# Gate/up weight sums of a layer's first half written to DRAM and loaded again in its second half

## The chip, the cores and the metric

The kernel runs on the 8 cores of one Trainium2 chip. Each core computes one element of the batch (2048 tokens) on its own; the cores exchange nothing. The metric is the time on the device of the slowest core, in microseconds (us). Median of three runs before the change: 2495.53 us (2494.45 to 2496.19). The engines are called TensorE (PE in the profile; its weight loads are PEld), VectorE (DVE), ScalarE (ACT), GpSimd (POOL) and SyncE (SP).

## The reference

Four layers; per layer and token, on the residual stream x (1024 wide):

```python
proj = x @ w_in[l]                          # five column groups
mix  = concat(short_gated_conv, multiscale_pool, chunked_sgu) @ w_o[l]
h    = layer_norm(ALPHA * x + mix)
gu   = h @ w_gate_up[l]                     # 1024 -> 2 x 2816
g, u = gu[..., :2816], gu[..., 2816:]
x    = layer_norm(ALPHA * h + (silu(g) * u) @ w_down[l])
```

Inputs and weights are float32. The change concerns `h @ w_gate_up[l]` alone.

## The kernel before, in words

A layer has a mixer stage (four groups of 512 tokens), an output projection (`out_tile`, 16 token tiles of 128) and the feed-forward part. The feed-forward part runs over two halves of the tokens (h = 0, 1; 1024 tokens each), called first and second half here. Each half runs over two slabs of the hidden width (`SLABS`: 12 and 10 tiles of 128 columns); a slab is a row of groups, one for each tile m, and then `down`, the second matrix product over 8 token tiles.

A group (`plain_blocks`, `summed_blocks`) computes 128 gate and 128 up columns for the 1024 tokens with seven block products instead of eight, in the way of Strassen and Winograd. The weight tile has four blocks of 4 x 128 columns: gate and up, each for the first and the second half of the 1024 inputs. Three of the seven products need sums of blocks, which stand in a separate tile, and two need differences, which overwrite two blocks of the weight tile in place. The token side has such sums too (`token_sums`, tile BX). The results are put together by VectorE, ScalarE and GpSimd out of PSUM (`sum_21`, `sum_12`, `sum_11`, `part_22`, `copy_u`, `copy_v`, `copy_w`, `sum_22`) and end in `product_1` and `product_2`, which free two of the PSUM banks that the group after the next takes.

Weights come by a fixed sequence of 77 loads a layer (`LOADS`) into 8 slots W of 128 x 2048 bf16 (512 KB); GpSimd issues them on its DMA queue, which converts float32 to bf16. `loads_to(k)` issues loads up to number k; each waits (`used_up`) until the last reader of the slot's former content is done, and GpSimd does nothing else meanwhile. In a half, positions 0 to 11 are gate/up tiles, then 6 down tiles, 10 gate/up tiles, 5 down tiles. The loop of a slab on GpSimd is: `sum_22` of group m, then `loads_to`.

VectorE makes the weight sums, for each group of both halves: `weight_sums_1` (lines 743 and 744) writes the three sums to `VW[:, g % 3]`, a buffer of three tiles of 128 x 1536 bf16 (384 KB each), after it has waited for the weight tile and for the end of group g-3; `weight_sums_2` (line 750) makes the two differences in place. It does so two groups ahead of TensorE, between its other work on the groups, in an order written out by hand; the tiles at the head of a slab are done during the down phase before it (12 and 13) and crammed into the first groups (14 and 15: variable `late`). TensorE waits on `v_wsum` before a group.

SP's program holds the DMA transpositions of the normalised tokens (`transpose_tile`, 16 after each norm, 128 x 1024 bf16 each), each after ScalarE's cast of the tile. Tiles 0 to 7 of the first norm are transposed before the first half, 8 to 15 during the down phase of the first half's first slab; ahead of tile 15 stand two loads of the next norm's parameters (`norm_params`, 512 KB each, line 1099; the transposition is line 1120). All of SP's DMAs are in the profile's queue q1 (hardware_dynamic), GpSimd's in q0 (software_dynamic).

Of the kernel before, what the change touches and what calls it, by code (L numbers as in the profile page):

```python
# [7 lines left out]
BF16 = mybir.dt.bfloat16  # L8
# [89 lines left out]
def build_program():  # L98
# [19 lines left out]
    c_flag_d = dr("c_flag", [128, 1]).ap()  # L118
    out_d = dr("out", [SEQ, D], F32, "ExternalOutput").ap()

    with ExitStack() as es:
# [48 lines left out]

        d_x = [sem(f"d_x{i}") for i in range(NT)]
# [28 lines left out]
        def used_up(k):  # L200

            l, pos = divmod(k, LOADS)
            if pos < 7:
                c, j = CHUNKS[2 * pos + 1]
                if c == "p":
                    return m_p, pair(l, 3, j) + 1
                return {"xa": m_xa, "gc": m_gc, "gb": m_gb, "u": m_u}[c], triple(l, 3, j) + 1
            if pos < 11:
                return m_out, otile(l, 15, 1) + 1
            h, p = divmod(pos - 11, 33)  # L210
            if p < 12:
                return m_fu2, group(l, h, p) + 1
            if p < 18:
                return m_out, dtile(l, h, 0, 7, 1) + 1
            if p < 28:
                return m_fu2, group(l, h, p - 6) + 1
            return m_out, dtile(l, h, 1, 7, 1) + 1

# [19 lines left out]
        def tensor_program(e):  # L238
# [86 lines left out]
            def plain_blocks(l, h, m):  # L325
# [4 lines left out]
                e.wait_ge(v_wsum, g + 1)  # L330
# [9 lines left out]
            def summed_blocks(l, h, m):  # L340
# [5 lines left out]
                ou, ov = PS[where[("fu", g)]], PS[where[("fv", g)]]  # L346
                if m == 0:
                    e.wait_ge(v_bsum, 2 * (2 * l + h) + 2)
# [227 lines left out]
        def vector_program(e):  # L576
# [156 lines left out]
            def weight_sums_1(l, h, m):  # L733
# [5 lines left out]
                if g >= 3:  # L739
                    e.wait_ge(m_fu2, g - 3 + 1)  # L740
                b = w[:].rearrange("p (b n) -> p b n", n=512)
# [4 lines left out]
            def weight_sums_2(l, h, m):  # L746

                e.wait_ge(v_wread, 2 * group(l, h, m) + 2)
# [46 lines left out]
            for l in range(DEPTH):  # L795
# [71 lines left out]
                for h in range(2):  # L867
                    for s, (m0, nm) in enumerate(SLABS):
                        for m in range(m0, m0 + nm):
# [4 lines left out]
                            if m != late - 1 and m < m0 + nm - 2:  # L874
                                weight_sums_1(l, h, m + 2 if m != late else m + 1)
                            if m == late:
                                weight_sums_2(l, h, m + 1)
# [3 lines left out]
                            if m != late and m != late - 1 and m < m0 + nm - 2:  # L881
# [5 lines left out]
                            if m == late:  # L887
# [6 lines left out]
                        for i in range(8):  # L894
# [17 lines left out]
                            if i in (5, 6):  # L912
                                if s == 0:
                                    weight_sums_1(l, h, 12 + i - 5)
                                    weight_sums_2(l, h, 12 + i - 5)
                                elif h == 0:
                                    weight_sums_1(l, 1, i - 5)
                                    weight_sums_2(l, 1, i - 5)
# [7 lines left out]
        def gpsimd_program(e):  # L926
            issued = [0]

            def loads_to(k):

                while issued[0] < min(k, LOADS * DEPTH):
# [6 lines left out]
                    else:  # L938
                        p = (pos - 11) % 33
                        src = w_gu_d[l, p] if p < 12 else w_dn_d[l, p - 12] if p < 18 else w_gu_d[l, p - 6] if p < 28 else w_dn_d[l, p - 22]  # L940
                    if k0 >= SLOTS:
                        e.wait_ge(*used_up(k0 - SLOTS))
                    e.dma_start(out=W[k0 % SLOTS][:], in_=src).then_inc(d_w[k0 % SLOTS], 16)  # L943
                    issued[0] += 1

# [91 lines left out]
            for l in range(DEPTH):  # L1037
# [34 lines left out]
                for h in range(2):  # L1072
                    f0 = base + 11 + 33 * h
                    for s, (m0, nm) in enumerate(SLABS):
                        loads_to(f0 + (8, 26)[s])
                        for m in range(m0, m0 + nm):
                            sum_22(group(l, h, m))
                            if h == 0 and m == 0:
                                rstd(l, 0, 15)
                            loads_to(f0 + m + (9 if s == 0 else 15))  # L1080
# [7 lines left out]
                        else:  # L1088
                            loads_to(f0 + 36)
# [6 lines left out]
        def sync_program(e):  # L1096
# [24 lines left out]

            for l in range(DEPTH):
                for i in range(NT):
                    if i == 15:
                        e.wait_ge(v_beta, norm(l, 0, 15) + 1)
                        norm_params(l, 1)
                    transpose_tile(l, 0, i)
                if l + 1 < DEPTH:
# [59 lines left out]
```

## Time and profile before

| | before |
|---|---|
| median of three runs | 2495.53 us |
| the profiled execution | 2494.8 us |
| its span (slowest core, core 7) | 2493.3 us |
| VectorE, ScalarE, GpSimd busy | 2025.5, 973.9, 730.7 us |
| DMA queue q0 (GpSimd) | 168.28 MB, 40.8% of 16 engines |
| DMA queue q1 (SP) | 53.58 MB, 10.0% of 16 engines |
| HBM read, written | 348.83 MB, 8.39 MB |

The span runs from the first to the last instruction of the slowest core; the execution's own time lies a little above it. Busy times are sums over the whole span, in stages with different limits. Line numbers (L743) are those of the kernel file before the change. A DMA's "us to landing" runs from its issue to the completion of its last packet. Layer 1, from which most rows are taken, has its first half from about 834 to 1043 us and its second from 1043 to 1256 us.

### The profile page before, as it was taken

The page shows a single profiled execution, that of the slowest core. Times are in us where ns is not written, and L with a number is a line of the kernel's source. Part 1 is how long each engine was busy: PE and PEld are TensorE (multiplying, and loading weights), DVE is VectorE, ACT ScalarE, POOL GpSimd, SP SyncE. Part 2 cuts the span into 40 slices and gives each one's busy share as a digit, 9 for nine tenths or more (in the row PEclk, how much of TensorE's full clock was granted, in tenths as well). Part 3 has the DMA queues.
Part 4 walks back from the last instruction along what each step waited for, and adds up shares of the span by engine and source line. Part 5 has one row for each costly group of instructions (what it writes and reads, how often), then busy time and mean ns, then how long its engine had stood idle before and what let it go on. Part 6 is the DMA issues. An engine that isn't in the chain of part 4 may idle for free.

```text
span 2493.3 us, 40058 instructions; the slowest of 8 cores (2489.4 to 2493.3 us)
## 1 busy us (share of the span) xinstructions
PE 2414.7 (97%) x11616; PEld 1101.4 (44%) x11616; DVE 2025.5 (81%) x3273; ACT 973.9 (39%) x1616; POOL 730.7 (29%) x991
## 2 busy tenths in 40 slices
PE   7999999999999999999999999999999999999998
PEld 3444444444444444444444444444444444444443
DVE  5879787877888978787788887878878888787887
ACT  3444333424434433343434442433344444243233
POOL 5432322312442222221254222322125413122221
PEclk9999999999999999999999999999999999999999
DMA  8245572756415558365530554845643156474472
GB/s 196 50 73 89 91 133 50 122 88 108 68 26 81 91 89 136 56 117 95 93 64 26 94 93 78 144 66 100 114 77 56 40 81 103 76 144 77 96 138 80
DMA packets 174451, 224.42 MB, mean 90 GB/s; under 512 B 126736, under 2 KB 126864, under 8 KB 174240
## 3 DMA queue, kind: packets, MB, share of 16 engines
q0 software_dynamic: 48768, 168.28, 40.8%
q1 hardware_dynamic: 125472, 53.58, 10.0%
q8 instruction: 101, 1.65, 0.3%
q14 instruction: 110, 0.90, 0.1%
HBM read 348.83 MB, written 8.39 MB: 143 GB/s over the span
## 4 chain that ended last, share of the span: by engine, by line
PE 76%; DVE 8%; issue 7%; POOL 5%; DMA 2%; ACT 2%; DVEq 0%; POOLq 0%; ACTq 0%; SPq 0%
PE P L322 39%; PE P L367 21%; PE P L317 7%; PE P L280 7%; POOL SM L980 2%; DVE X L714 1%; POOL VR L973 1%; DMA W<-w_chunks 1%; PE P L268 1%; DVE VW L743 1%; DVE VW L744 1%; DVE X L687 1%; DVE X L708 1%; POOL TR L1010 1%; PE P L300 1%
## 5 line engine op out<-in xcount | busy, mean ns | idle before, releaser
L367 PE MATMUL P<-W,BIG 128*128 128x512 bf16 x2816 | 610.4, 379 | 0.0
L367 PEld LDWEIGHTS P<-W,BIG 128*128 128x128 bf16 x2816 | 275.5, 98 | 332.3
L280 PE MATMUL P<-XT,W 128*128 128x512 bf16 x1792 | 407.9, 383 | 9.1 <-DVE BIG L658 6.1
L687 DVE SCALAR_TENSOR_TENSOR X<-X,P 128x1024 f32<-128x1024 f32 x192 | 234.0, 1219 | 156.3 <-PE P L367 137.8
L322 PE MATMUL P<-TR,W 128*128 128x512 bf16 x1408 | 332.6, 379 | 11.4 <-DVE VR L756 11.4
L322 PE MATMUL P<-XT,W 128*128 128x512 bf16 x1408 | 332.6, 379 | 7.3 <-DVE X L687 7.3
L322 PE MATMUL P<-XT,VW 128*128 128x512 bf16 x1408 | 331.3, 379 | 2.1 <-DVE W L750 2.1
L469 ACT ACTIVATE ER<-X,MV 128x1024 bf16<-128x1024 f32 x128 | 146.9, 1148 | 318.7 <-DVE MV L695 318.7
L280 PEld LDWEIGHTS P<-XT,W 128*128 128x128 bf16 x1792 | 173.2, 99 | 221.2 <-issue 22.3
L1020 POOL TENSOR_TENSOR ER<-ER 128x512 f32<-128x512 f32 x88 | 112.9, 1283 | 380.0 <-DVE ER L771 380.0
L317 PE MATMUL P<-W,BIG 128*128 128x512 bf16 x1024 | 221.7, 379 | 0.9 <-DMA W<-w_o_t 0.7
L322 PEld LDWEIGHTS P<-TR,W 128*128 128x128 bf16 x1408 | 137.2, 98 | 179.4 <-issue 15.3
L480 ACT ACTIVATE XB<-X 128x1024 bf16<-128x1024 f32 x112 | 117.6, 1050 | 252.8 <-DVE X L714 252.8
L1020 POOL TENSOR_TENSOR ER<-VR,ER 128x512 f32<-128x512 f32 x88 | 111.0, 1262 | 357.2 <-DVE ER L771 357.2
L322 PEld LDWEIGHTS P<-XT,W 128*128 128x128 bf16 x1408 | 137.5, 98 | 174.3 <-issue 9.1
L490 ACT ACTIVATE VR<-P 128x512 f32<-128x512 f32 x176 | 104.8, 595 | 275.4 <-PE P L322 275.4
L322 PEld LDWEIGHTS P<-XT,VW 128*128 128x128 bf16 x1408 | 137.2, 98 | 170.0 <-issue 5.8
L502 ACT ACTIVATE ER<-P 128x512 f32<-128x512 f32 x176 | 105.1, 597 | 265.7 <-PE P L322 265.7
L1015 POOL TENSOR_TENSOR MV<-MV,CNH 128x1 f32<-128x1 f32 x128 | 75.8, 592 | 449.3 <-DVE MV L701 449.3
L756 DVE TENSOR_TENSOR VR<-P,VR 128x512 f32<-128x512 f32 x176 | 121.5, 691 | 105.2 <-PE P L322 91.5
L943 POOL DMA_DIRECT2D W<-w_gu_t x176 | 97.5, 559 | 325.1 <-PE P L367 249.8
L322 PE MATMUL P<-TR,VW 128*128 128x512 bf16 x704 | 180.6, 379 | 10.9 <-ACT VR L496 10.9
(89 smaller groups left out, 3123.4 us busy)
## 6 DMA issues: line engine op xcount, KB each, us to landing
W<-w_gu_t POOLq DMA_DIRECT2D x176, 512.0 KB, 12.2
W<-w_dn_t POOLq DMA_DIRECT2D x88, 512.0 KB, 5.2
W<-w_chunks POOLq DMA_DIRECT2D x28, 512.0 KB, 10.3
W<-w_o_t POOLq DMA_DIRECT2D x16, 512.0 KB, 10.2
out<-X SPq DMA_DIRECT2D x16, 512.0 KB, 2.7
X<-x SPq DMA_DIRECT2D x14, 512.0 KB, 5.3
GBUF<-ln_g SPq DMA_DIRECT2D x8, 512.0 KB, 9.7
BBUF<-ln_b SPq DMA_DIRECT2D x8, 512.0 KB, 12.5
```

Source lines behind the costliest of these rows:

```text
L280: r = e.matmul(o[:], lhsT=w[:, half, k, :], rhs=XT[:, k, n * 512:(n + 1) * 512], start=(k == 0), stop=(k == 7))
L317: r = e.matmul(o[:], lhsT=MIX[:, k, i * 128:(i + 1) * 128], rhs=w[:, k % 2, nh * 512:(nh + 1) * 512], start=(k == 0), stop=(k == 7))
L322: r = e.matmul(o[:], lhsT=lhs[:, k, :], rhs=rhs(k), start=(first and k == 0), stop=(k == 3), skip_group_check=not first)
L367: r = e.matmul(o[:], lhsT=ACT_[:, k, i * 128:(i + 1) * 128], rhs=ws[k // 2][:, k % 2, nh * 512:(nh + 1) * 512], start=(k == 0), stop=(k == ...
L469: e.activation(out=SQ, in_=X[:, i, :], func=AF.Square, bias=MV[:, k % 32, 2:3], accum_out=MV[:, k % 32, 3:4]).then_inc(a_sq, 1)
L480: e.activation(out=XB[k % 3][:], in_=X[:, i, :], func=AF.Copy).then_inc(a_cast, 1)
L490: e.activation(out=FU[g % 2], in_=PS[where[("fu", g)]][:], func=AF.Copy).then_inc(a_fu, 1)
L502: e.activation(out=FW[g % 2], in_=PS[where[("fv", g)]][:], func=AF.Copy).then_inc(a_fw, 1)
L687: e.scalar_tensor_tensor(out=X[:, i, :], in0=X[:, i, :], scalar=alpha, in1=PP[b // 2][:], op0=ALU.mult, op1=ALU.add, accum_out=None if kn ...
L756: e.tensor_tensor(out=FU[g % 2], in0=PS[where[("fx", g)]][:], in1=FU[g % 2], op=ALU.add).then_inc(v_c21, 1)
L943: e.dma_start(out=W[k0 % SLOTS][:], in_=src).then_inc(d_w[k0 % SLOTS], 16)
L1020: e.tensor_tensor(out=FW[g % 2], in0=FV[g % 2], in1=FW[g % 2], op=ALU.subtract).then_inc(g_c22, 1)
```

## The change

In the first half VectorE makes sums and differences as before. SP then writes both tiles of a group to DRAM (`keep_sums`): the sums tile (384 KB) to `sums_v` and the weight tile with its two differences (512 KB) to `sums_w`, both bf16. In SP's program the writes of tiles 0 to 11 stand ahead of the transposition of token tile 8, tile 12 ahead of that of token tile 14, tile 13 ahead of the norm parameters and the transposition of token tile 15, and tiles 14 to 21 behind it. Three semaphores `d_st`, taken in turn, count the writes.

`sums_kept` waits for a tile's two writes. It is called by VectorE ahead of `weight_sums_1` for tile m (for the write of tile m-3, whose buffer is overwritten), by GpSimd ahead of the reload of a slot that held a first half's gate/up tile, and by GpSimd ahead of each load of a kept tile.

In the second half VectorE makes no weight sums. GpSimd loads the modified weight tiles in place of the float32 ones, in the same positions, and the sums tiles by `load_sums`: tiles 0 to 2 after the last group of the first half, tile m+3 after `sum_22` of group m. TensorE waits for these loads (`d_sl`, `d_w`) instead of `v_wsum`.

```diff
@@ -116,6 +116,8 @@
     c_pinv_d = dr("c_pinv", [128, 2, 16]).ap()
     c_pinvw_d = dr("c_pinvw", [128, 2]).ap()
     c_flag_d = dr("c_flag", [128, 1]).ap()
+    sums_w_d = dr("sums_w", [NFF, 128, 2048], BF16, "Internal").ap()
+    sums_v_d = dr("sums_v", [NFF, 128, 1536], BF16, "Internal").ap()
     out_d = dr("out", [SEQ, D], F32, "ExternalOutput").ap()
 
     with ExitStack() as es:
@@ -168,6 +170,8 @@
         BX = TR[:, 0:3072].bitcast(BF16).rearrange("p (j k t) -> p j k t", j=3, t=512)
 
 
+        d_st = [sem(f"d_st{r}") for r in range(3)]
+        d_sl = [sem(f"d_sl{r}") for r in range(3)]
         d_x = [sem(f"d_x{i}") for i in range(NT)]
         d_id, d_const, d_par, d_bt, d_mask, d_wsp, d_gb, d_wp, d_out = (sem(n) for n in ("d_id", "d_const", "d_par", "d_bt", "d_mask", "d_wsp", "d_gb", "d_wp", "d_out"))
         d_w = [sem(f"d_w{r}") for r in range(SLOTS)]
@@ -216,6 +220,14 @@
                 return m_fu2, group(l, h, p - 6) + 1
             return m_out, dtile(l, h, 1, 7, 1) + 1
 
+        def summed(l, m):
+
+            return NFF * l + m
+
+        def sums_kept(e, l, m):
+
+            e.wait_ge(d_st[summed(l, m) % 3], 32 * (summed(l, m) // 3 + 1))
+
         def transposed(e, q):
 
             for p in range(max(NT, q - 2), q + 1):
@@ -327,7 +339,10 @@
                 g = group(l, h, m)
                 c0 = 1024 * h
                 s = VW[:, g % 3, :].rearrange("p (b k n) -> p b k n", b=3, n=128)
-                e.wait_ge(v_wsum, g + 1)
+                if h == 0:
+                    e.wait_ge(v_wsum, summed(l, m) + 1)
+                else:
+                    e.wait_ge(d_sl[summed(l, m) % 3], 16 * (summed(l, m) // 3 + 1))
                 if m == 0:
                     transposed(e, xtile(l, 0, 8 * h + 7))
                 ou = bank(("fu", g), v_t22, g + 1)
@@ -344,6 +359,8 @@
                 w = W[slot(l, gload(h, m))][:].rearrange("p (b k n) -> p b k n", b=4, n=128)
                 s = VW[:, g % 3, :].rearrange("p (b k n) -> p b k n", b=3, n=128)
                 ou, ov = PS[where[("fu", g)]], PS[where[("fv", g)]]
+                if h == 1:
+                    e.wait_ge(d_w[slot(l, gload(h, m))], loaded(l, gload(h, m)))
                 if m == 0:
                     e.wait_ge(v_bsum, 2 * (2 * l + h) + 2)
                 ox, oy = PS[where[("fx", g)]], PS[where[("fy", g)]]
@@ -738,6 +755,8 @@
                 e.wait_ge(d_w[slot(l, pos)], loaded(l, pos))
                 if g >= 3:
                     e.wait_ge(m_fu2, g - 3 + 1)
+                if m >= 3:
+                    sums_kept(e, l, m - 3)
                 b = w[:].rearrange("p (b n) -> p b n", n=512)
                 s = VW[:, g % 3, :].rearrange("p (b n) -> p b n", n=512)
                 e.tensor_tensor(out=s[:, 0:2, :], in0=bass.AP(w, 0, [[2048, 128], [1024, 2], [1, 512]]), in1=b[:, 3, :].unsqueeze(1).to_broadcast([128, 2, 512]), op=ALU.add).then_inc(v_wread, 1)
@@ -745,7 +764,7 @@
 
             def weight_sums_2(l, h, m):
 
-                e.wait_ge(v_wread, 2 * group(l, h, m) + 2)
+                e.wait_ge(v_wread, 2 * summed(l, m) + 2)
                 w = W[slot(l, gload(h, m))]
                 e.tensor_tensor(out=bass.AP(w, 512, [[2048, 128], [512, 2], [1, 512]]), in0=bass.AP(w, 512, [[2048, 128], [-512, 2], [1, 512]]),
                                 in1=bass.AP(w, 1536, [[2048, 128], [-512, 2], [1, 512]]), op=ALU.subtract).then_inc(v_wsum, 1)
@@ -871,20 +890,20 @@
                             sum_21(g)
                             sum_12(g)
                             late = m0 + 1 if s == 1 else m0 - 1
-                            if m != late - 1 and m < m0 + nm - 2:
+                            if h == 0 and m != late - 1 and m < m0 + nm - 2:
                                 weight_sums_1(l, h, m + 2 if m != late else m + 1)
-                            if m == late:
+                            if h == 0 and m == late:
                                 weight_sums_2(l, h, m + 1)
                             if m > m0:
                                 product_1(l, h, m - 1)
                                 product_2(l, h, m - 1)
-                            if m != late and m != late - 1 and m < m0 + nm - 2:
+                            if h == 0 and m != late and m != late - 1 and m < m0 + nm - 2:
                                 weight_sums_2(l, h, m + 2 if m != late else m + 1)
                             sum_11(g)
                             if h == 0 and m == 0:
                                 variance(l, 0, 15)
                             part_22(g)
-                            if m == late:
+                            if h == 0 and m == late:
                                 weight_sums_1(l, h, m + 2)
                                 weight_sums_2(l, h, m + 2)
                         product_1(l, h, m0 + nm - 1)
@@ -909,13 +928,9 @@
                                     gamma(l, 1, t - 1)
                                 if h == 1 and i >= 2:
                                     beta(l, 1, t - 2)
-                            if i in (5, 6):
-                                if s == 0:
-                                    weight_sums_1(l, h, 12 + i - 5)
-                                    weight_sums_2(l, h, 12 + i - 5)
-                                elif h == 0:
-                                    weight_sums_1(l, 1, i - 5)
-                                    weight_sums_2(l, 1, i - 5)
+                            if s == 0 and h == 0 and i in (5, 6):
+                                weight_sums_1(l, 0, 12 + i - 5)
+                                weight_sums_2(l, 0, 12 + i - 5)
                         if s == 1 and h == 0:
                             variance(l, 1, 7)
             variance(DEPTH - 1, 1, 15)
@@ -937,11 +952,28 @@
                         src = w_o_d[l, pos - 7]
                     else:
                         p = (pos - 11) % 33
-                        src = w_gu_d[l, p] if p < 12 else w_dn_d[l, p - 12] if p < 18 else w_gu_d[l, p - 6] if p < 28 else w_dn_d[l, p - 22]
+                        m = p if p < 12 else p - 6 if 18 <= p < 28 else None
+                        if m is None:
+                            src = w_dn_d[l, p - 12] if p < 18 else w_dn_d[l, p - 22]
+                        elif pos < 44:
+                            src = w_gu_d[l, m]
+                        else:
+                            sums_kept(e, l, m)
+                            src = sums_w_d[m]
                     if k0 >= SLOTS:
                         e.wait_ge(*used_up(k0 - SLOTS))
+                        lu, pu = divmod(k0 - SLOTS, LOADS)
+                        if 11 <= pu < 23 or 29 <= pu < 39:
+                            sums_kept(e, lu, pu - 11 if pu < 23 else pu - 17)
                     e.dma_start(out=W[k0 % SLOTS][:], in_=src).then_inc(d_w[k0 % SLOTS], 16)
                     issued[0] += 1
+
+            def load_sums(l, m):
+                e.wait_ge(m_fu2, group(l, 1, m) - 2)
+                sums_kept(e, l, m)
+                if m < 3:
+                    sums_kept(e, l, 19 + m)
+                e.dma_start(out=VW[:, group(l, 1, m) % 3, :], in_=sums_v_d[m]).then_inc(d_sl[summed(l, m) % 3], 16)
 
             def value_weights(l):
                 if l > 0:
@@ -1077,6 +1109,8 @@
                             sum_22(group(l, h, m))
                             if h == 0 and m == 0:
                                 rstd(l, 0, 15)
+                            if h == 1 and m + 3 < NFF:
+                                load_sums(l, m + 3)
                             loads_to(f0 + m + (9 if s == 0 else 15))
                         if s == 0:
                             loads_to(f0 + 20)
@@ -1086,6 +1120,9 @@
                                 column_params(l + 1)
                                 spatial_params(l + 1)
                         else:
+                            if h == 0:
+                                for m in range(3):
+                                    load_sums(l, m)
                             loads_to(f0 + 36)
                             if h == 1 and l + 1 < DEPTH:
                                 value_weights(l + 1)
@@ -1119,12 +1156,26 @@
                 e.wait_ge(a_cast, k + 1)
                 e.dma_start_transpose(out=XT[:, :, i * 128:(i + 1) * 128], in_=XB[k % 3][:]).then_inc(d_t[k % 3], 16)
 
+            def keep_sums(l, m):
+                e.wait_ge(v_wsum, summed(l, m) + 1)
+                r = summed(l, m) % 3
+                e.dma_start(out=sums_v_d[m], in_=VW[:, group(l, 0, m) % 3, :]).then_inc(d_st[r], 16)
+                e.dma_start(out=sums_w_d[m], in_=W[slot(l, gload(0, m))][:]).then_inc(d_st[r], 16)
+
             for l in range(DEPTH):
                 for i in range(NT):
+                    if i == 8:
+                        for m in range(12):
+                            keep_sums(l, m)
+                    if i == 14:
+                        keep_sums(l, 12)
                     if i == 15:
+                        keep_sums(l, 13)
                         e.wait_ge(v_beta, norm(l, 0, 15) + 1)
                         norm_params(l, 1)
                     transpose_tile(l, 0, i)
+                for m in range(14, NFF):
+                    keep_sums(l, m)
                 if l + 1 < DEPTH:
                     for i in range(NT):
                         if i == 15:
```

## Rows read from the trace of the kernel before

**Rows 1.** Page, busy us of an engine, share of the span, instructions.

```profile
PE 2414.7 (97%) x11616; PEld 1101.4 (44%) x11616; DVE 2025.5 (81%) x3273; ACT 973.9 (39%) x1616; POOL 730.7 (29%) x991
```

**Rows 2.** Stretches: us, busy PE, PEld, DVE, ACT, POOL, PEclk, DMA share, GB/s.

```profile
946.00:1008.00 62.00, 58.76 (x272) 26.21 (x271) 50.67 (x82) 28.18 (x50) 18.36 (x22) 1.00 0.87 145
...
1158.00:1221.00 63.00, 59.77 (x276) 26.61 (x275) 51.66 (x83) 28.19 (x50) 18.96 (x23) 1.00 0.80 128
```

**Rows 3.** TensorE's waits, 1158 to 1221: total us, times, longest.

```profile
PE P L322 <- DVE VR L756: 1.4, 1, 1.4
PE P L322 <- DVE W L750: 0.3, 1, 0.3
```

**Rows 4.** Timeline of VectorE, 957 to 972: start us, us, instruction.

```profile
957.29 0.69 DVE L750 TENSOR_TENSOR W<-W 128x1024 bf16<-128x1024 bf16 x1
...
970.26 0.68 DVE L743 TENSOR_TENSOR VW<-W 128x1024 bf16<-128x1024 bf16 x1
970.86 0.42 DVE L744 TENSOR_TENSOR VW<-W 128x512 bf16<-128x512 bf16 x1
...
971.79 0.68 DVE L782 TENSOR_TENSOR BIG<-P,ER 128x512 bf16<-128x512 f32 x1
```

**Rows 5.** Timeline of GpSimd and TensorE in the second half, 1060 to 1075.

```profile
1069.66 1.26 POOL L1020 TENSOR_TENSOR ER<-ER 128x512 f32<-128x512 f32 x1 [3.95 <-DVE ER L771]
...
1072.91 1.89 PE L322 MATMUL P<-XT,VW 128*128 128x512 bf16 x8
```

**Rows 6.** DMA issue at 1010.6: queue, count, KB, us to landing.

```profile
W<-w_gu_t POOLq DMA_DIRECT2D x1, 512.0 KB, 5.2
```

**Rows 7.** DMA queues, 2480 to 2493: packets, MB, share of 16 engines.

```profile
q1 hardware_dynamic: 596, 2.11, 40.3%
```

**Rows 8.** DMA queues, 836 to 859.6.

```profile
q0 software_dynamic: 1014, 3.70, 96.9%
```

**Rows 9.** Timeline of SP's queue, 930 to 962.

```profile
948.29 2.40 SPq L1120 DMA_TRANSPOSE XT<-XB  x1
```

**Rows 10.** DMA queues, 960.5 to 978.5, and the issue at 948.29.

```profile
q0 software_dynamic: 777, 2.82, 93.1%
q1 hardware_dynamic: 767, 0.26, 16.5%
...
XT<-XB SPq DMA_TRANSPOSE x1, 35.9
```

**Rows 11.** Timeline of GpSimd at 962, and that issue's us to landing.

```profile
962.26 0.58 POOL L943 DMA_DIRECT2D W<-w_gu_t  x1
...
W<-w_gu_t POOLq DMA_DIRECT2D x1, 512.0 KB, 16.3
```

**Rows 12.** DMA issues of the whole span: transpositions, median us to landing.

```profile
XT<-XB SPq DMA_TRANSPOSE x112, 3.1
```

**Rows 13.** Timeline of TensorE, 971.5 to 973.9.

```profile
973.62 0.59 PE L322 MATMUL P<-XT,W 128*128 128x512 bf16 x2
```

**Rows 14.** Layer 3: weight load m = 21, its landing, VectorE's sums of 17.

```profile
2190.95 0.58 POOL L943 DMA_DIRECT2D W<-w_gu_t  x1
...
W<-w_gu_t POOLq DMA_DIRECT2D x1, 512.0 KB, 14.1
...
2198.94 0.68 DVE L743 TENSOR_TENSOR VW<-W 128x1024 bf16<-128x1024 bf16 x1
```

**Rows 15.** Stretches after two waits of TensorE at a layer's start.

```profile
1274.60:1278.00 3.40, 3.40 (x10) 1.16 (x9) 2.28 (x7) 0.87 (x2) 1.78 (x6) 0.50 1.05 148
657.00:663.60 6.60, 5.65 (x14) 2.12 (x15) 4.92 (x11) 2.30 (x4) 3.91 (x8) 0.50 1.07 153
```

**Rows 16.** Timeline of VectorE in slab 0, 837 to 871.

```profile
837.30 0.69 DVE L750 TENSOR_TENSOR W<-W 128x1024 bf16<-128x1024 bf16 x1
...
870.71 0.68 DVE L743 TENSOR_TENSOR VW<-W 128x1024 bf16<-128x1024 bf16 x1
```

**Rows 17.** DMA queues, 950 to 960.5.

```profile
q1 hardware_dynamic: 254, 0.97, 34.2%
```

## The prediction

> **What bounds the kernel now.** I read the page's busy shares first: TensorE is busy 97% of the span [rows 1]. All that can be won lies in its idle time, 2493.3 - 2414.7 = 79 us, so the question is where it idles in the stretches that the change touches, and what could make it idle more. Then the stretches of a layer, taken for layer 1: in the second slab of a half TensorE is busy 58.8 of 62 us (first half of the tokens) and 59.8 of 63 us (second half) at the full granted clock, while the DMA engines are 0.87 and 0.80 busy [rows 2]. Then the waits of TensorE in the second half's second slab: 1.4 us for VectorE's L756 and 0.3 us for its weight difference L750 [rows 3]; the rest of the 3.2 us idle there is for others. The reader should see there that VectorE's weight sums, 1.8 us a group (0.68 + 0.42 + 0.69 us, [rows 4]), are nearly everywhere hidden under TensorE's 6.04 us a group, and cost it only 1.7 us once a half, where the sums of three tiles are crammed together. Last, because the change adds 81 MB of writes (88 x 0.917 MB) on SP's DMA queue, I looked at what stands in that queue when the new DMAs reach it. That view decides.
>
> **What the change takes away.** In each layer's second half VectorE makes no sums: 22 groups x 1.8 us x 4 layers is 157 us of VectorE, of which TensorE waits for 0.3 + 1.4 = 1.7 us a layer [rows 3]. Gain: 4 x 1.7 = 6.8 us. The rest of the 157 us is time in which VectorE is idle instead. Were all of the 3.2 us to go, it would be 13 us; nothing more is to be gained in that stretch.
>
> **What it adds in the second half.** GpSimd issues 22 loads of 384 KB a layer, 19 of them each behind a sum_22. For group m+3 the buffer is free when group m is done, and sum_22 of that group ends at 1070.92; the next group's products start at 1072.91, and those that use the new tile one period later, at 1078.95 [rows 5]. That is 8.0 us, and without the sums ahead of it on VectorE the sum_22 comes up to 1.8 us earlier. A lone 512 KB load lands 5.2 us after its issue [rows 6], and its place in the queue costs it one weight tile, 3.2 us at the pace worked out below from float32 sources; the new weight tiles are read as bf16, half the bytes. So it lands in time, with 1 us to spare at the old pace. At the head of a slab five or six weight tiles are ahead of it; at the old 3.2 us each they would make it up to 6 us late in each of 8 slabs (48 us), at the 1.3 us that a 512 KB store takes (below) not at all. I take 0, by the store, whose packets need no conversion either. What GpSimd waits for there was written half a layer ago.
>
> **What it adds in the first half.** Each group's sums tile and modified weight tile, 896 KB, are written by SP on the hardware queue. The price: the last output stores move 2.11 MB in 40.3% of 16 engines x 13 us = 83.8 us of engine time [rows 7]; so 0.524 MB take 1.3 us on 16 engines and the 0.917 MB 2.28 us. Between 836 and 859.6 the weight loads take 0.969 x 16 x 23.6 = 366 us of engine time for 3.70 MB [rows 8], 3.24 us a tile, 0.405 us for each of its 8 packets on an engine. The lone load's 5.2 us less 3.2 leaves 2 us for start and end.
>
> *Where the write is late.* VectorE's weight_sums_1 of tile m now waits for the write of tile m-3, and GpSimd's reload of that tile's slot waits for it too. In slab 1 the first of these that matters is the write of tile 14. Its sums are ready at 957.98 [rows 4]. But SP's queue then holds the transposition of token tile 15, issued at 948.29 [rows 9] behind the two norm parameter loads, and this lands 35.9 us after its issue, at 984.2 [rows 10]. The reason is in the packets of 960.5 to 978.5: 777 on the load queue, 767 on SP's [rows 10]. The engines take one packet of each queue in turn, so a transposition of small packets (1024 of 256 B) is paced by weight packets of 0.4 us as long as the load queue has a backlog. A queue's own packets go in the order of issue, as I read it; so the write of tile 14 waits for the transposition to end.
>
> When does that end? The last weight tile of the slab that can still be issued is m = 21, at 962.26, landing 16.3 us later at 978.56 [rows 11]; the down tiles behind it need the slot of tile 14 and so the very write. With no load left the rest of the transposition (a quarter) runs alone: a whole one lands in 3.1 us at the median [rows 12], so 0.5 us. Then the write's 2.28 us: 981.3. VectorE wants to start the sums of tile 17 at 970.26 [rows 4]: 11.1 us late. Queued behind them on VectorE are the products of group 14 (end 972.47, [rows 4]), which free the PSUM banks that TensorE takes at 973.62 [rows 13]; slack 1.15 us. sum_22 on GpSimd waits behind the blocked reload, for the same write, and comes no later. Against the slack stands the write of tile 13, which goes out just ahead of the parameter loads and delays the load burst by about half of its 2.28 us; the two cancel. Layer 3: 2190.95 + 14.1 + 2.8 - 2198.94 = 8.9 us [rows 14]; layers 0 and 2 repeat the pattern and count as layer 1. Sum: 3 x 11.1 + 8.9 = 42 us. Bounds: below, 0, if the write passes the transposition; above, the whole time to 984.2 + 2.3, 16 us a layer. I take the worked one.
>
> *The clock.* After TensorE's wait near 1274 the granted clock is 0.50 for 3.4 us, and near 657 for 6.6 us [rows 15]; a wait of 1.4 us left it at 1.00 [rows 2, 3]. Half speed for 3.4 to 6.6 us costs 1.7 to 3.3 us. A stall of 11 us should fall under the first kind or a longer one; I take 2 a layer, 8 us, with 0 and 13 us as ends.
>
> *Slab 0.* Here the loads are backlogged until about 860. In turn with them, 16 packets per engine of a write last 16 x 0.405 + 2.28 = 8.8 us, longer than a group. Tile 2's sums end at 837.99 [rows 16]; from 840 on the writes of 2, 3, 4 and 5 end at 848.8, 857.6, 866.3 and 875.1 if the backlog lasts. Tile 8's sums, at 870.71 [rows 16], would be 4.4 us late, 3.2 past a slack like that above; but the backlog of some eight tiles (26 us, plus three writes, from 836 to 869) runs out about then, and with one load as partner tile 5 is written by 871.8. So 0 to 3 us a layer; I take 1, 4 us in all.
>
> **Sum.** -6.8 + 42 + 8 + 4 = +47 us on the profiled execution's 2494.8 us: 2542 us. The median of the runs, 2495.53, is 0.7 us above that execution, which changes nothing here.
>
> A row and a rule disagree at one place. The packets of the two queues alternate one for one [rows 10]. The Trainium skill (DMA: Bandwidth & Descriptors, Queues, rings and completion order) says that an engine drains a whole packet of about 9 to 17 descriptors from one ring before it turns to the next. By that rule the transposition's 64 descriptors on an engine would need four to eight turns, an estimated 3 us instead of 20, and the sum would lose its 42 and 8, as in rival 1; the 35.9 us of the row speak for the measured alternation.
>
> **Rivals.**
> 1. *The write does not queue behind the transposition*, or the transposition ends soon. For it: SP's DMAs are separate transfers, and half of the transpositions land within 3.1 us [rows 12]. Against: the 35.9 us here, at a place that every first half repeats. Without the wait the write of tile 14, ready at 958, lands near 969 (2.0 of start and end, 8.8 in turn with loads), before 970.26. Then -6.8 + 4: 2492 us, and 2488 without the term of slab 0. This is the other side; it decides at a landing of tile 14's write before 971.4.
> 2. *The DMA engines themselves are too slow for the added bytes.* For it: 0.87 busy before [rows 2], and SP's DMAs took 34.2% of 16 engines for 0.97 MB in 950 to 960.5 [rows 17], by which a write of 0.917 MB costs 3.4 us, with a load's 3.24 that is 6.6 us a group, over the 6.04. Over 20 groups 0.6 us each is up to 12 us a layer; less 2 for what overlaps the terms above, 10 a layer: 2542 + 40 = 2582 us. Late sums tiles at the slab heads of the second half would come out at a like time (48 at most). Against: a load that issues alone lands in 5.2 us [rows 6], so the queue does run empty.
>
> **How the numbers follow.** Forecast 0.68, rival 1 0.16, rival 2 0.16. The forecast's own range: 9 to 14 us of stall and clock a layer in the mean, slab 0 from 0 to 12, gain 7 to 13, so 2520 to 2565. The stated range, 2510 to 2585, adds a stall half as long below and rival 2 above, and leaves out rival 1. A difference under 0.2%, 5 us, can't be told from none: rival 1 falls 0.10 on faster and 0.06 on same; slower has the rest, 0.84.
>
> **What would show it.** In each of the four first halves, some 28 us into the second slab: one TensorE gap of 8 to 13 us, released through VectorE's product, behind a VectorE wait in weight_sums_1 that a DMA of the sums ended; the transposition of tile 15 still landing over 25 us after issue, the writes landing right behind it; the granted clock at 0.50 for some us after the gap. In the second half's second slab the 1.4 and 0.3 us gone. Wrong: no such gap (rival 1), or gaps spread over the groups of both slabs, or waits of TensorE for the sums tiles (rival 2).

## The result, and the profile after

The changed kernel takes 2584.99 us at the median of four runs (2577.44 to 2602.02), against 2495.53 before: ratio 1.037 (95% interval 1.032 to 1.042). Here and below, runs in which the cores of one die were granted a visibly lower clock are left out of times and ratios. The kernel is slower, as forecast; but 2542 was forecast, the median lies at the very end of the range (2510 to 2585), and by the ratio, 2495.53 x 1.0367 = 2587, the time is just over it. The loss was 90 us where 47 had been worked out. The profiled execution took 2577.4 us; its rows follow.

The page of the changed kernel: busy us of the engines, then the two DMA queues (packets, MB, share of 16 engines).

```profile
PE 2430.6 (94%) x11616; PEld 1103.7 (43%) x11616; DVE 1883.8 (73%) x3009; ACT 972.6 (38%) x1616; POOL 778.3 (30%) x1079
...
q0 software_dynamic: 55808, 202.89, 37.8%
q1 hardware_dynamic: 150816, 134.33, 19.1%
```

VectorE has lost 142 us of work against [rows 1], and TensorE's share fell from 97 to 94%. TensorE's waits over the whole span, and VectorE's for the writes and for the weight loads (total us, times, longest):

```profile
PE P L334 <- DVE BIG L801: 69.5, 13, 13.4
...
PE P L334 <- DVE VR L775: 6.9, 4, 2.6
...
PE P L384 <- DMA W<-w_dn_t: 3.8, 3, 2.5
```

```profile
DVE VW L762 <- DMA sums_w<-W: 83.9, 16, 14.2
...
DVE VW L762 <- DMA W<-w_gu_t: 3.4, 2, 2.1
```

L801 is `product_2`, the old L782; it was no cause of a TensorE wait before. VectorE stands at L762, the first instruction of `weight_sums_1`, until a write of `keep_sums` has landed, and the products behind it keep the PSUM banks from TensorE; it hardly ever stands there for a weight load. Timelines of VectorE in layer 1 and of TensorE in the first halves of all four layers (start us, us, instruction, in brackets the idle time before it and what ended it), and of SP's queue in layer 1 with the us to landing of its DMAs:

```profile
1010.64 0.69 DVE L762 TENSOR_TENSOR VW<-W 128x1024 bf16<-128x1024 bf16 x1 [13.19 <-DMA sums_w<-W]
...
379.25 0.59 PE L334 MATMUL P<-XT,W 128*128 128x512 bf16 x1 [10.71 <-DVE BIG L801]
1013.02 0.59 PE L334 MATMUL P<-XT,W 128*128 128x512 bf16 x1 [12.12 <-DVE BIG L801]
1649.40 0.58 PE L334 MATMUL P<-XT,W 128*128 128x512 bf16 x1 [12.37 <-DVE BIG L801]
2284.43 0.58 PE L334 MATMUL P<-XT,W 128*128 128x512 bf16 x1 [13.37 <-DVE BIG L801]
```

```profile
975.48 2.39 SPq L1157 DMA_TRANSPOSE XT<-XB  x1
...
986.13 3.10 SPq L1163 DMA_DIRECT2D sums_w<-W  x1
...
XT<-XB SPq DMA_TRANSPOSE x1, 30.6
...
sums_w<-W SPq DMA_DIRECT2D x1, 512.0 KB, 24.4
```

These answer to [rows 4, 9, 10 and 13]: one gap in each first half, where it was expected. The transposition of token tile 15, issued at 975.5, lands 30.6 us later, at 1006.1, and the write of tile 14 behind it at 1010.6, 24.4 us after its issue. The four gaps are 48.6 us; the other 20.9 of L801's 69.5 us are in slab 0, but for 0.5.

Stretches of the changed kernel (us, busy PE, PEld, DVE, ACT, POOL, PEclk, DMA share, GB/s): slab 0 of layer 1, and the half-clock stretch around the gap of layer 1; then the DMA queues of the first stretch.

```profile
862.00:902.00 40.00, 34.14 (x150) 14.78 (x149) 29.13 (x49) 14.95 (x28) 9.11 (x10) 0.96 1.03 237
1006.20:1016.30 10.10, 3.28 (x8) 1.20 (x9) 4.82 (x8) 1.67 (x3) 1.79 (x2) 0.50 1.06 259
```

```profile
q0 software_dynamic: 1124, 4.08, 64.6%
q1 hardware_dynamic: 1670, 5.32, 37.9%
```

In slab 0 the DMA engines have hardly a free moment up to 902 (a share of 1.03: packets overlap a little). The forecast had seen the backlog end near 869, which is 888 here, as layer 1 begins 19.2 us later. In the gap of layer 1 the granted clock falls to 0.50, that is from 2.4 to 1.2 GHz, some five us after TensorE's last matmul and stays there for 3.3 us of TensorE work after the gap.

And the cores, which differed by under 4 us before:

```profile
core 0: 2575.7 us, clock 0.983
core 1: 2540.2 us, clock 0.989
core 2: 2574.7 us, clock 0.983
core 3: 2551.5 us, clock 0.986
core 4: 2558.7 us, clock 0.984
core 5: 2575.9 us, clock 0.984
core 6: 2575.3 us, clock 0.983
core 7: 2550.8 us, clock 0.985
```

Of each pair of neighbours (0 and 1, 2 and 3, and so on) one is 17 to 36 us slower.

### The profile page after: what moved, and what is told of

It reads as the page before. It is cut to its first block, busy times and chain, and to the rows that moved or that the text cites. A ratio compares the mean times of both kernels' runs of the same rounds, so it can differ in the third digit from the quotient of the medians.

```text
span 2575.9 us, 40410 instructions; the slowest of 8 cores (2540.2 to 2575.9 us)
## 1 busy us (share of the span) xinstructions
PE 2430.6 (94%) x11616; PEld 1103.7 (43%) x11616; DVE 1883.8 (73%) x3009; ACT 972.6 (38%) x1616; POOL 778.3 (30%) x1079
## 4 chain that ended last, share of the span: by engine, by line
PE 69%; DMA 11%; DVE 7%; issue 6%; POOL 5%; ACT 2%; DVEq 0%; SPq 0%; POOLq 0%; ACTq 0%
PE P L334 31%; PE P L384 22%; DMA sums_w<-W 8%; PE P L329 8%; PE P L292 7%; POOL SM L1012 2%; DMA W<-w_dn_t 1%; POOL VR L1005 1%; DVE X L731 1%; DMA W<-w_chunks 1%; PE P L280 1%; POOL TR L1042 1%; DVE VW L762 1%; PE P L312 1%; DVE SM L599 1%
## 5 line engine op out<-in xcount | busy, mean ns | idle before, releaser
L334 PE MATMUL P<-XT,W 128*128 128x512 bf16 x1408 | 344.4, 389 | 76.7 <-DVE BIG L801 69.5
L775 DVE TENSOR_TENSOR VR<-P,VR 128x512 f32<-128x512 f32 x176 | 121.6, 691 | 208.1 <-PE P L334 194.6
L725 DVE SCALAR_TENSOR_TENSOR X<-X,MV,GBUF 128x1024 f32<-128x1024 f32 x128 | 164.0, 1281 | 0.1
## 6 DMA issues: line engine op xcount, KB each, us to landing
W<-w_gu_t POOLq DMA_DIRECT2D x88, 512.0 KB, 14.7
sums_w<-W SPq DMA_DIRECT2D x88, 512.0 KB, 12.4
```

Of the source, the lines that this page charges most:

```text
L334: r = e.matmul(o[:], lhsT=lhs[:, k, :], rhs=rhs(k), start=(first and k == 0), stop=(k == 3), skip_group_check=not first)
L725: e.scalar_tensor_tensor(out=X[:, i, :], in0=X[:, i, :], scalar=MV[:, k % 32, 2:3], in1=GBUF[:], op0=ALU.add, op1=ALU.mult).then_inc(v_gam, 1)
L775: e.tensor_tensor(out=FU[g % 2], in0=PS[where[("fx", g)]][:], in1=FU[g % 2], op=ALU.add).then_inc(v_c21, 1)
```

## The experiments

Two theories. *The queue*: the writes are late because SP's transposition is ahead of them, and it crawls beside a backlog of weight loads. *The bytes*: the DMA engines can't carry the added traffic, wherever it stands (rival 2). Ratios are to the kernel before on the same chip, with 95% intervals; where none is given the profiled execution's time stands.

**The transposition last.**

```diff
                     if i == 15:
-                        keep_sums(l, 13)
+                        for m in range(13, NFF):
+                            keep_sums(l, m)
                         e.wait_ge(v_beta, norm(l, 0, 15) + 1)
                         norm_params(l, 1)
                     transpose_tile(l, 0, i)
-                for m in range(14, NFF):
-                    keep_sums(l, m)
```

> SP issues the norm parameters and the transposition of token tile 15 behind the writes of tiles 14 to 21 instead of ahead of them; nothing else changes. Theory (the writes queue behind the slow transposition): the TensorE gap of 11 to 13 us in the second slab of each first half (48.6 us in all) goes, and with it the half-speed stretches of 10 to 14 us after it (about 10 us of TensorE time); slab 0 keeps its 20 us. Time about 2518 us (2505 to 2530). Rival (the DMA engines can't carry the added bytes, wherever the transposition stands): the gaps move or spread, time at least 2555 us.

Measured: ratio 1.023 (1.021 to 1.025), the profiled execution 2548.6 us: neither expected range. The cores say why:

```profile
core 0: 2504.9 us, clock 0.993
core 1: 2547.1 us, clock 0.990
```

TensorE's waits of core 1 in layer 1's second slab:

```profile
PE P L334 <- DVE BIG L801: 5.7, 3, 2.4
```

The one gap of 12 us is gone, and the faster core of each pair comes to 2500 to 2505 us, at or just under the lower end of what the queue theory asked. The slower core shown has three smaller gaps instead, each behind a VectorE wait for a write. Both theories hold a part.

**Semaphores of their own for sums tile and weight tile.** `d_st` counts the sums tile alone, a new `d_sw` for each m the weight tile:

```diff
-            e.wait_ge(d_st[summed(l, m) % 3], 32 * (summed(l, m) // 3 + 1))
+            e.wait_ge(d_st[summed(l, m) % 3], 16 * (summed(l, m) // 3 + 1))
+        def tile_kept(e, l, m):
+            e.wait_ge(d_sw[m], 16 * (l + 1))
```

with `tile_kept` on GpSimd, for the reloads and the loads of weight tiles.

> The order of the changed kernel, but the write of the sums tile and the write of the weight tile count on semaphores of their own: VectorE waits for the sums tile alone, GpSimd's reload for the weight tile alone. Theory (in slab 0 the writes are late because each waits its turn behind a weight tile's write and the load backlog, and VectorE needs only the first of the two): the sums tile lands 4 to 5 us before the weight tile in slab 0, so its 20 us of gaps fall to under 6 us; in slab 1 it lands 2.7 us earlier, so the gap there falls from 12 to about 9 us. Time about 2545 us. Rival (bytes alone): sums tiles land as late as both did, time at least 2565 us.

> Both edits together. Theory: no gap over 3 us in either slab, the second half's 1.7 us a layer saved: 2490 to 2500 us, near the kernel before. Rival (bytes): at least 2540 us.

Measured: 1.037 (1.035 to 1.040) with the split alone, 1.019 (1.018 to 1.021) with both edits: the first as the unsplit kernel, the second hardly better than the transposition alone (1.023). The expectation missed both times; that VectorE waits for two tiles where it needs one is not the main cost.

**The writes alone, the loads alone.** The first is the kernel before plus `keep_sums` and its waits; in the second only layer 0 writes.

> The kernel before plus the writes of the first half with all their waits; the second half makes its sums as before and nothing that was written is read. Theory (the whole cost lies in the writes, the loads of the second half cost nothing and win 1.7 us a layer): the same gaps in both slabs, time 5 to 10 us over the changed kernel, so 2585 to 2595 us. Rival (part of the cost comes from the loads of the second half): below 2570 us.

> The changed kernel, but only layer 0 writes its tiles; layers 1 to 3 load layer 0's in their second halves (their feed-forward results are therefore those of wrong weights) and wait for no write. Theory (the second half wins 1.7 us a layer, all the cost lies in the writes of the first half): layers 1 to 3 have no gap over 2 us in a first half beyond the 1.6 and 1.4 us of the kernel before, TensorE's waits in the second half's second slab are 1.4 us for ScalarE alone; layer 0 costs the 25 us that it costs in the changed kernel: 2495.5 + 25 - 3 x 1.7 = 2515 us (2508 to 2522). Rival (the loads of the second half cost something too, hidden behind the writes' gaps): over 2530 us.

Measured: 1.041 (1.039 to 1.043; some 2598 us, just over the expected 2595) and 1.008 (1.006 to 1.010; 2515.9 us). The whole cost lies in the writes, and the loads of the second half, in bf16, cost nothing. In layer 1 of the loads-alone kernel (830 to 1260) TensorE waits only as in the kernel before, without the second half's 1.4 and 0.3 us:

```profile
PE P L334 <- ACT VR L513: 3.0, 2, 1.6
PE P L334 <- DVE X L704: 1.8, 1, 1.8
PE P L334 <- DVE VR L775: 1.4, 1, 1.4
PE P L334 <- DVE W L769: 0.3, 1, 0.3
```

**Sums tiles alone, in two orders.** Only the 384 KB tile is written and loaded; in the second half the weight tile comes in float32 again and `weight_sums_2` is made again:

```diff
-                e.dma_start(out=sums_w_d[m], in_=W[slot(l, gload(0, m))][:]).then_inc(d_st[r], 16)
...
+                if h == 0:
+                    e.wait_ge(v_wread, 2 * summed(l, m) + 2)
+                else:
+                    e.wait_ge(d_w[slot(l, gload(h, m))], loaded(l, gload(h, m)))
```

Once with the transposition last, and once with it ahead, as in the changed kernel:

> The changed kernel with the transposition of token tile 15 last and only the sums tile written and loaded (384 KB a group); the second half loads the plain weight tile and VectorE makes the differences, 0.69 us a group. Theory (what is left in slab 0 and 1 after the transposition is moved is bytes on saturated DMA engines: 8 weight packets of 0.44 us and 16 write packets of 0.165 us on an engine are 6.1 us a group against TensorE's 6.04): with 8 write packets of 0.13 us it is 4.6 us a group, no gap of slab 0 is left, and the cores of a pair differ by under 10 us instead of 45: 2490 to 2500 us. Rival (the writes cost by their order and waits, not by their bytes): 2520 us or more, as with both tiles and the transposition last (2550).

> The sums tile alone is written and loaded, as in the run before, but the norm parameters and the transposition of token tile 15 stand again ahead of the writes of tiles 14 to 21, as in the changed kernel. Theory (the stall of slab 1 is the queue, not the bytes): with 384 KB in place of 896 KB the TensorE gap some 28 us into the second slab of each first half is back, 8 to 12 us, while slab 0 has none; the time is 30 to 50 us over the same kernel with the transposition last (2551), so 2580 to 2600. Rival (the gap came from the bytes of both tiles): no gap over 4 us in the first halves.

Measured: 2552.3 us, an expectation missed by 50 us, and 2592.8 us, as expected, but by one run. The waits of TensorE, first with the transposition last, then with it ahead:

```profile
PE P L333 <- DMA VW<-sums_v: 49.9, 8, 8.7
```

```profile
PE P L333 <- DMA VW<-sums_v: 46.9, 8, 8.3
PE P L333 <- DVE BIG L802: 40.4, 4, 11.2
```

The first halves came out as theory said: with 384 of 896 KB a group and the transposition last no wait for a product is left at all, in slab 0 or 1; with the transposition ahead the four gaps of slab 1 are back, 8.9 to 11.2 us, and slab 0 still has none. That parts the two: slab 1's large gap is the queue, slab 0's gaps the bytes. One thing else went with the bytes, GpSimd's wait for the weight tile's write ahead of a reload; no run takes that wait away alone. Against it as the cause, VectorE in the changed kernel waited 83.9 us for writes and 3.4 us for weight loads. What the expectation missed lies in the second half. The sums tiles stand on GpSimd's queue behind five weight tiles at a slab's head, which are float32 again here; TensorE waits 8 times, once for each slab of the four second halves. It is the "up to 6 us in each of 8 slabs" of the prediction, which the changed kernel is spared because its weight tiles are bf16. The last link was put to a run of its own:

```diff
# gpsimd_program
-                            if h == 1 and m + 3 < NFF:
-                                load_sums(l, m + 3)
# sync_program: ahead of the second norm's transpositions
+                for m in range(3, 15):
+                    load_sums(l, m)
```

(tiles 0 to 2 ahead of the norm parameters of the first half, 15 to 21 ahead of the second norm's tile 7).

> Sums tiles alone, transposition of token tile 15 last, and the second half's sums tiles loaded by SP on its own queue instead of GpSimd's, where they stood behind five or six float32 weight tiles at the head of a slab. Theory (the 50 us of TensorE's waits for sums tiles in the run with GpSimd's loads are the place in that queue): a load in turn with weight packets takes 8 x 0.4 + 1 us and 4 us of start, under the 9 us there are; those waits fall under 6 us in all, the first halves stay without gaps: 2490 to 2502 us. Rival (the DMA engines are too busy at the slab heads for any such load): 2530 us or more.

Measured: 0.9988 (0.9979 to 0.9998), 2491.1 us, all cores within 9 us:

```profile
PE P L333 <- DMA VW<-sums_v: 3.6, 3, 2.2
```

So the idea of the change can be had without loss when more than half of the bytes are left out and each DMA is put where no backlog is ahead of it in its queue; it then wins some 3 us, 0.02 to 0.21% by the interval.

**Two tiles alone.** Tiles 14 and 15 of each layer written and loaded, VectorE making the rest:

> The kernel before, with only tiles 14 and 15 written in the first half and loaded in the second (the two whose sums are crammed in at a slab's head), and the norm parameters and the transposition of token tile 15 behind these two writes; VectorE makes all other sums in both halves. Theory (the gain is only the 1.4 + 0.3 us at the second half's second slab, the cost only the added bytes and the queue): two tiles of 22 add 7 MB of writes, no gap in the first half grows; 2495.5 - 6.8 = 2489 us (2486 to 2493). Rival (any write in the load burst of slab 1 makes VectorE late): 2495 us or more.

Measured: 1.011 (1.007 to 1.014). A miss, and on the rival's side: VectorE waits for the two writes, which fall into the load burst at the slab's head, and TensorE for a sums load. The waits of the slowest core:

```profile
DVE VW L765 <- DMA sums_w<-W: 17.3, 7, 3.6
...
PE P L335 <- DMA VW<-sums_v: 5.3, 2, 4.1
```

On the faster core of each pair of neighbours the gain is there: 2480 to 2490 us, against 2500 to 2512 on the other.

**The transposition late in the kernel before**, a control: `e.wait_ge(v_wsum, group(l, 0, 15) + 1)` ahead of the norm parameters.

> The kernel before; SP only holds the norm parameters and the transposition of token tile 15 until the sums of tile 15 are done. Control for moving the transposition: theory, within 0.2% of the kernel before (2491 to 2500 us), since nothing in the first half reads that tile and VectorE's sums at the slab's head wait for their own order, not for the loads. Rival (the transposition in the load burst costs the kernel before something): 3 us or more faster.

Measured: 1.0001 (0.9991 to 1.0011). Moving it is worth nothing by itself.

**One tile's sums kept on the chip.** The wait that the change removes needs only that fewer sums are made at the slab's head:

```diff
+KEPT = (15,)
+        VNS = sb("VNS", [128, 5 * SW], BF16)
+        VK = VNS[:, 0:1536].rearrange("p (q n) -> p q n", q=1)
...
+        def sums_tile(g, m):
+            return VK[:, KEPT.index(m), :] if m in KEPT else VW[:, g % 3, :]
...
             def weight_sums_1(l, h, m):
+                if h == 1 and m in KEPT:
+                    return
```

> The kernel before, with the sums of tile 15 alone kept from the first half to the second, in on-chip memory (the buffers of the mixer's normalised values, which rest in the feed-forward part); no DMA is added. In the second half VectorE makes for tile 15 only the differences. Theory (TensorE waits 1.4 us there because three tiles' sums are crammed together): that wait goes in the second half, 4 x 1.4 us: 2490 us (2487 to 2493), every core alike. Rival (VectorE's slack there is used up by something else): within 2 us of the kernel before.

Measured: 0.9967 (0.9954 to 0.9979), 2486 us, faster than both kernels and a little better than the 2487 to 2493 expected. In layer 1's second half (1145 to 1215) the 1.4 us wait for the crammed sums is gone; the first wait of the slab, now 1.8 us, is put down to L772 (`sum_21`) in place of ScalarE:

```profile
PE P L333 <- DVE VR L772: 1.8, 1, 1.8
PE P L333 <- DVE W L766: 0.3, 1, 0.3
```

That is about 1.2 us a layer, 5 of the 8 us; where the other 3 come from was not followed.

## Why the prediction was right in its direction and wrong in its size

On the profiled executions the span grew by 2575.9 - 2493.3 = 82.6 us. By the terms of the sum:

- *The gain*, 6.8 us: 5.5. TensorE's waits for L756/L775 fell by 4.5 us and for the differences by 1.0 us, the 1.4 and 0.3 us of the second halves being gone; 1.2 us was given back in the first half of layer 3. Right to about 1 us.
- *The write behind the transposition*, 42 us: 48.6. The place, the wait, the chain through the products and, in layers 0 to 2, the length of one gap (11.1 forecast, 10.7 to 12.4 measured) were right; layer 3, forecast at 8.9, had the longest, 13.4. The two writes took 4.5 us after the transposition (1006.06 to 1010.55), not 2.28. No load was left beside them and the DMA engines were busy throughout (a share of 1.05), but they moved 259 GB/s, where the price has 0.917 MB in 2.28 us, 402 GB/s; why was not followed.
- *The clock*, 8 us: mis-sized. TensorE's busy time rose by 15.9 us, and the number of its instructions did not change. The half-clock stretches carry 41.4 us of TensorE work against 12.5 before, which is 14.4 us lost: 9.7 us at the four gaps behind the transposition, for which the 8 us were meant, and 9.4 us in slab 0 and its down phase, where none had been priced, less 4.6 us that fell away at the layers' starts. Slab 0's gaps of 3 to 4 us brought stretches of their own.
- *Slab 0*, 4 us: the step that failed. It cost 20.4 us of gaps, 3.8 us of late down tiles behind them, and the 9.4 us of clock. The sum took a load at 3.24 us and a write at 2.28, 5.5 us of DMA time in a group of 6.04, and let the backlog run out by 869 (888 here). Measured over 862 to 902: 0.646 x 16 x 40 / 4.08 MB x 0.524 / 16 = 3.3 us a load and 0.379 x 16 x 40 / 5.32 x 0.917 / 16 = 2.6 us a write, 5.9 us on the slowest core. With 5.9 of 6.04 taken, the engines were still busy at 902, and the alternation with weight packets, priced at 8.8 us a write, went on past 888: the writes of tiles 2, 3 and 4 landed at 872.2, 881.1 and 891.0, and VectorE waited for them 0.4, 3.3 and 4.4 us. For a backlog that lasts, the prediction's own working has 4.4 - 1.15 = 3.2 us a layer; 5.1 us were measured in the mean. The write of tile 2 also needed 14.6 us from issue to landing where I had 10.8:

```profile
sums_w<-W SPq DMA_DIRECT2D x1, 512.0 KB, 14.6
sums_v<-VW SPq DMA_DIRECT2D x1, 384.0 KB, 9.9
```

- The loads of the second half, priced at 0 between 0 and 48: 0, as the loads-alone run shows. The other end was real too, for float32 weights.

So rival 2 was partly true, and a part of it belonged into the sum: it had been held against a row of a quiet stretch [rows 6] where the burst stretch [rows 8, 17] decides. The runs show the other part of the miss in the pairs of cores: on the faster core of a pair the forecast would have been near (2540 to 2559 us). The time is that of the slowest, and the rows before the change, where every core hides its DMAs, could not show which that would be. The same sum of a load and a write, over the like 40 us of layer 1 on each core (from 14.7 us after the slab's first matmul), parts the cores of the changed kernel. It is 5.77 to 5.89 us on the faster cores 1, 3, 4 and 7, with 0 to 1.3 us of gaps for products in that slab, and 5.94 to 6.23 us on cores 0, 2, 5 and 6, with 4.0 to 6.4 us. Over the whole span TensorE waits 36 to 45 us for products on the faster cores and 64 to 70 us on the others; for late down tiles it waits 10 to 13 us and 2 to 4 us.

The alternation one for one held. From 990 to 1003 both queues moved 589 packets, 91% of the transposition's 256 B packets had a weight packet start within 6 ns of their end (about 19% would by chance), and the transposition again took 30.6 us. The Trainium skill (DMA: Bandwidth & Descriptors, Queues, rings and completion order), cited in the prediction, says that an engine drains a whole packet of about 9 to 17 descriptors from one ring before it switches; by the packets' starts that is not what happened here. The prediction's estimate of 3 us by that rule was too low all the same: in each of the four to eight turns the load queue would take a turn too, 3.24 us at the price of a weight tile, an estimated 13 to 26 us in all. So it is the order of the packets that parts the rule from the alternation, and the landing time does not.

What stays open: why one core of each pair of neighbours is slower. The Trainium skill (HBM Reference, Specifications (TRN2)) says that the two cores of a domain share its bandwidth. That agrees with the pairs. But with the sums tiles alone and GpSimd's loads the cores of a pair still differ by 25 to 33 us (2510.7 against 2544.1 on cores 3 and 2), and only with SP's loads do they come together; no run here separated the two cores of a pair, so the cause is not shown.

## What to carry to other kernels

A new DMA is priced by what stands in its queue when it gets there and by what the other queues hold at that moment, not by its bytes alone: look up the landing time of the slowest DMA ahead of it, in each stage. Add up the DMA engines' time for one period of the loop with the new traffic, at the packet times of the busy stretch and for the slowest core; here, at 5.9 to 6.2 us of a period of 6.04, the backlog of a burst lasted far into the slab and waits on writes became waits of the loop, while on the cores at 5.8 to 5.9 us TensorE hardly waited for a product there. And before writing 81 MB a core to relieve an engine that is not the bound, find the one wait that it causes: here three crammed sums, which one tile kept on the chip removed.

## What the runs showed of the hardware that I had not expected

- The two writes of a group on SP's queue, priced at 2.3 us from the kernel's last output stores, landed 14.6 us after the second's issue beside a load burst.
- One core of each pair of neighbours became 17 to 36 us slower where the DMA engines were busy throughout slab 0, and with the transposition last the pairs were near 2505 and 2547 us; with the sums tiles alone and SP's loads all eight came within 9 us again.
- A TensorE gap of 3.7 us (ending at 893.4) was followed by 3.4 us of half clock; the gap of 2.2 us ten us earlier (at 883.6) was not. The length of the gap alone does not decide: one of 2.5 us (at 295.6) was followed by 3.4 us of half clock as well, one of 3.1 us (at 680.4) left the granted clock at full.
